# Interleaving the Conformer's front and back generators by estimated cost instead of in turn

## The chip, the cores and the metric

The kernel runs on the 8 cores of one Trainium2 chip. Each core has five engines with a queue of their own, which run in the order in which the program was written and wait for one another by semaphores: TensorE (PE, matmuls), VectorE (DVE), ScalarE (ACT), GpSimd (POOL) and SyncE (SP, which issues DMA). The metric is the device time of the slowest core in microseconds, as the median of several executions. The cores don't talk to one another; each has one prompt of 2048 tokens and 16 samples of one token.

## What is computed

A trunk of two layers with residual connections. Layer 0 is gated linear attention beside a short convolution; layer 1, the one that the change touches, is a Conformer convolution module of width 1024. Cut to that layer:

```python
def odd_layer(h, buf, w_in, b_in, w_dw, b_dw, ln_g, ln_b, w_out, b_out):
    a, a_gate, z = jnp.split(h @ w_in + b_in, 3, axis=-1)
    u = a * jax.nn.sigmoid(a_gate)
    y, new_buf = causal_dwconv(u, buf, w_dw)          # depthwise, width 31
    y = jax.nn.silu(layernorm(y + b_dw, ln_g, ln_b)) * jax.nn.silu(z)
    return y @ w_out + b_out, new_buf
...
    x = x + out
return rmsnorm(x, final_norm_g), ...
```

## The kernel before

The program has three stages, one after the other: A (the attention), B (the short convolution) and C (the Conformer module, from about 1.22 ms on). Stages A and B are not touched. Stage C does the 16 samples first, and then the prompt in eight tiles of 256 tokens (NT). The work of one tile is written as two Python generators. Their `yield`s cut it into pieces, and the engines' queues hold the pieces in the order in which `mergeC` lets the generators run.

`frontC` of a tile, in pieces: two pieces that scale 128 tokens by their RMS norm (xnC, on VectorE) and transpose them into h1T on TensorE. Then for each of eight blocks c of 128 channels three pieces:

- the gate: Sigmoid on ScalarE (sgb), the load of the 31 diagonal matrices of this block's taps (dgr, 992 KB, from SyncE's queue, two buffers), the product uc on VectorE, and the 16 projection matmuls of the next block (h1T,Wic; none after the eighth block). It reads both halves of a PSUM bank and then frees it;
- the convolution: 31 matmuls (uc,dgr) into one PSUM bank;
- the statistics: ScalarE reads the bank twice (yc with the bias, yst with its square), GpSimd copies yc into the other half of yst, and one matmul of 512 columns (yst,onesdiv) adds to the sums of the layer norm.

`backC` of a tile, in 15 pieces: one piece b0 that turns the sums into mean and rstd; eight pieces Z0 to Z7 (two VectorE operations, 8 matmuls for z, two Silu on ScalarE and a product ycT on GpSimd); then for each half s of 128 tokens two pieces O (the bias matmul boutb and 8 matmuls of Woc, and the addition to the residual on VectorE), and a finishing piece fin: two Square operations over the finished rows on ScalarE, Ln and Exp on ScalarE for the RMS norm, the scaled result on VectorE, and the store of y (512 KB) from SyncE's queue:

```python
P.stt(resid[ti][:ntok, :], resid[ti][:ntok, :], rstd2[:ntok, :], fgbc[:ntok, :], ALU.mult, ALU.mult)
...
P.dma("sp", D["y"][ti * 128:(ti + 1) * 128, :], resid[ti].all())
...
```

The front of tile 0 runs alone. Then `mergeC(frontC(Tc + 1), backC(Tc))` runs seven times, and last the back of tile 7 alone. Before the change `mergeC` takes a piece of each generator in turn. The front has 26 pieces and the back 15, so that the back is used up when the front still has eleven to go. There is no other planner: the order of pieces is the order in each queue. All PSUM tiles come from a ring of eight banks (`ring.get`), of which three are held during a tile. The waits before an instruction are worked out from what it reads and writes.

Of the kernel before, what the change touches and what calls it, by code (L numbers as in the profile page):

```python
# [257 lines left out]
def build_nc(stop_after=None, debug_resid=False):  # L258
    nc = bass.Bass("TRN2", target_bir_lowering=False)
    D = {}  # L260
    with ExitStack() as es:
# [527 lines left out]
        with ExitStack() as esC:  # L789
# [32 lines left out]
            def frontC(Tc, sample, C):  # L822
# [4 lines left out]
                for s in range(nsub):  # L827
                    ti = 16 if sample else Tc * nsub + s
                    P.ts("dve", xnC[:ntok, :], resid[ti][:ntok, :], rstd1[:ntok, ti:ti + 1], ALU.mult)
                    transposes_to(lambda: h1T[:, :, s * 128:s * 128 + ntok], xnC, ntok, 8, identb, e="dve")  # L830
                    yield
                if sample:
                    sccb, bT, ucs, ufs = C["sccb"], C["bT"], C["ucs"], C["ufs"]
                    P.dma("sp", D["ccs"][:, 0:29, :], D["scc"][:, 1:30, :])
# [19 lines left out]
                for c in range(8):  # L854
                    pab = nxt
                    pa, pag = pab[:, 0:N], pab[:, 256:256 + N]
                    sgc = sgb[c % 2]
                    P.act(sgc[:, :N], pag, AF.Sigmoid, bias=smalls["binc"][:, 8 + c:9 + c])
                    dgt = dgr[dgi[0] % 2]
                    dgi[0] += 1  # L860
                    if not dg_built[0]:
                        for j in range(31):
                            P.ts("dve", dgt[:, j, :], identb.all(), smalls["wdT"][:, c, j:j + 1], ALU.mult)
                        P.dma("act", D["dgd"][c].re("p (j q) -> p j q", j=31), dgt.all())
                    else:
                        P.dma("sp", dgt.all(), D["dgd"][c].re("p (j q) -> p j q", j=31))
                    if not sample:
                        P.stt(uc[c][:, 30:30 + NT], pa, smalls["binc"][:, c:c + 1], sgc[:, :N], ALU.add, ALU.mult)
                        if last:
                            P.stt(ufl[:, c, :], pab[:, NT - 30:NT], smalls["binc"][:, c:c + 1], sgc[:, NT - 30:NT],  # L870
                                  ALU.add, ALU.mult)
                    else:
                        P.stt(ufs[:, c, :], pa, smalls["binc"][:, c:c + 1], sgc[:, :N], ALU.add, ALU.mult)
                        P.copy("dve", ucs[:, c, :], ufs[:, c, :])
                    ring.release(pab)
                    if c + 1 < 8:
                        nxt = proj_c(c + 1)
                    yield
                    py = ring.get()
                    if not sample:  # L880
                        for j in range(31):
                            P.mm(py[:, :N], dgt[:, j, :], uc[c][:, j:j + NT], start=(j == 0), stop=(j == 30))
                        if not last:
                            P.copy("pool", uc[c][:, 0:30], uc[c][:, NT:NT + 30])
                    else:
                        for j in range(30):
                            P.mm(py[:, :N], dgt[:, j, :], bT[:, c, :].re("p (s j) -> p j s", j=30)[:, j, :],
                                 start=(j == 0), stop=False)
                        P.mm(py[:, :N], dgt[:, 30, :], ucs[:, c, :], start=False, stop=True)
                    yield  # L890
                    ys = yst[c % 2]
                    P.act(yc[:, c, :N], py[:, :N], AF.Identity, bias=smalls["bdw"][:, c:c + 1])
                    P.act(ys[:, 1, :], py[:, :N], AF.Square, bias=smalls["bdw"][:, c:c + 1])
                    P.copy("pool", ys[:, 0, :], yc[:, c, :N])
                    P.mm(pst[:, 0:2 * N], onesdiv.all(), ys.all().re("p a n -> p (a n)"), start=(c == 0), stop=(c == 7))
                    yield
                dg_built[0] = True
                FRC[(Tc, sample)] = pst

            def backC(Tc, sample, C):  # L900
# [12 lines left out]
                P.copy("act", prs, var[:, :N])  # L913
                P.stt(nmr, mean, -1.0, var[:, :N], ALU.mult, ALU.mult)
                ring.release(pst)
                yield
                for c in range(8):
                    P.tt("dve", dd[c % 2][:, :N], yc[:, c, :N], prs, ALU.mult)
                    P.tt("dve", t2[c % 2][:, :N], dd[c % 2][:, :N], nmr, ALU.add)
# [5 lines left out]
                          bias=smalls["lnb"][:, c:c + 1])  # L925
                    P.act(szc[c % 2][:, :N], pz[:, :N], AF.Silu, bias=smalls["binc"][:, 16 + c:17 + c])
                    P.tt("pool", ycT[:, c, :N], sl[c % 2][:, :N], szc[c % 2][:, :N], ALU.mult)
                    yield
                ring.release(prn)
                for s in range(nsub):  # L930
                    ti = 16 if sample else Tc * nsub + s
                    for n in range(2):
                        pout = ring.get()
                        P.mm(pout[:ntok, :], onesb[0:1, :ntok], boutb[0:1, n * 512:(n + 1) * 512], start=True, stop=False)
                        for c in range(8):
# [1 line left out]
                                 start=False, stop=(c == 7))  # L937
                        P.tt("dve", resid[ti][:ntok, n * 512:(n + 1) * 512], pout[:ntok, :],
                             resid[ti][:ntok, n * 512:(n + 1) * 512], ALU.add)
                        yield  # L940
                    for n in range(2):
                        P.act(ring.get()[:ntok, :], resid[ti][:ntok, n * 512:(n + 1) * 512], AF.Square,
                              accum_out=ssq2h[:ntok, n:n + 1])
# [4 lines left out]
                        P.dma("sp", D["ys"].all(), resid[ti][:ntok, :])  # L948
                    else:
                        P.dma("sp", D["y"][ti * 128:(ti + 1) * 128, :], resid[ti].all())  # L950
                    yield
                if sample:
                    ufs, usTc = C["ufs"], C["usTc"]
                    for half in range(2):
# [16 lines left out]
                        "szc": [P.sbuf("szc%d" % i, [128, N], F32, esx) for i in range(2)],  # L971
                        "ycT": P.sbuf("ycT", [128, 8, N], BF16, esx)}

            def mergeC(*gens):
                gens = [g for g in gens if g is not None]
                while gens:
                    for g in list(gens):
                        try:
                            next(g)
                        except StopIteration:  # L980
                            gens.remove(g)

            with ExitStack() as esCs:
                C = work_bufs(esCs, NS, 1)
# [106 lines left out]
```

How the kernel before makes its waits and increments, by code:

```python
    def _emit_waits(self, e, deps):  # L111
        for k, v in deps.items():
            if self.known[e].get(k, 0) >= v:
                continue
            self.eng[e].wait_ge(self.semobj[k], v)
            self.ninstr[e] += 1
            self.known[e][k] = v
# [29 lines left out]
    def op(self, e, fn, reads=(), writes=(), inc=True):  # L147
        reads = [r for r in reads if isinstance(r, View)]
        writes = [w for w in writes if isinstance(w, View)]
        self._emit_waits(e, self._deps(e, reads, writes))
        ins = fn()
        self.ninstr[e] += 1
        if inc:
            self.cnt[e] += 1
            ins.then_inc(self.semobj[e], 1)
            val = self.cnt[e]
        else:
            val = self.cnt[e] + 1
        self._record(e, val, reads, writes)
        return ins
# [1 line left out]
    def dma(self, q, out, in_, **kw):  # L162
# [4 lines left out]
        if getattr(out.buf, "is_dram", False) and not getattr(in_.buf, "is_dram", False):  # L167
            owner = in_.buf
        if owner.dsem is None:
            owner.dsem = "d%d_%s" % (self.nbuf, owner.name)
            self.nbuf += 1
            self.semobj[owner.dsem] = self.es.enter_context(self.nc.semaphore(owner.dsem))
        ins = self.eng[q].dma_start(out=out.ap, in_=in_.ap, **kw)
        self.ninstr[q] += 1
        owner.dcnt += 16
        self.dcnts[owner.dsem] = owner.dcnt
        ins.then_inc(self.semobj[owner.dsem], 16)
        self._record(owner.dsem, owner.dcnt, reads, writes)
        return ins
```

## Time and profile before

| | us |
|---|---|
| median of 3 runs | 2074.52 |
| the 3 runs | 2074.49, 2074.52, 2191.16 |
| the profiled execution, its own time | 2070.07 |
| its span on the slowest core (core 3) | 2068.2 |
| spans of the other cores | 2055.6 to 2062.8 |
| TensorE busy, share of the span | 1324.8, 64% |
| mean granted clock of TensorE | 0.85 of 2.4 GHz |

The profiled execution took 1.9 us more than the span of its slowest core, and 4.5 us less than the median. Times are from the start of the span. In a timeline a row is a merged run of like instructions; the bracket at its end says how long the engine stood idle before it and who released it. The granted clock is given as a share of 2.4 GHz.

### The profile page before, as it was taken

How to read it: one execution, taken by the hardware profiler on the slowest of the kernel's cores; microseconds unless marked ns; L12 is line 12 of the kernel's file. 1: busy time of each engine (PE TensorE's matmuls, PEld its weight loads, DVE VectorE, ACT ScalarE, POOL GpSimd, SP SyncE). 2: the span in 40 equal slices, each digit the busy share in tenths (PEclk: the TensorE clock that was granted, in tenths of full speed). 3: DMA queues.
4: the chain of work that ended last, by engine and by line, in shares of the span. 5: the costliest groups of instructions: out<-in, count | busy, mean ns of one | idle time of the engine just before them, and what ended most of it. 6: DMA issues, size and time to landing. Idle time of an engine off the chain costs nothing.

```text
span 2068.2 us, 28069 instructions; the slowest of 8 cores (2055.6 to 2068.2 us)
## 1 busy us (share of the span) xinstructions
PE 1324.8 (64%) x9448; PEld 876.8 (42%) x9448; DVE 635.4 (31%) x1655; ACT 666.3 (32%) x1375; POOL 162.8 (8%) x291
## 2 busy tenths in 40 slices
PE   0025777777765434999999121478687778768785
PEld 0012333333331112777777021256555555556553
DVE  1312333333333544333333546202222121212122
ACT  0054434444431111221222020215343443535343
POOL 1011111100000100000000000001011110101101
PEclk9999888888886555999999655699989989889898
DMA  9955665510002542000000722241332323142331
GB/s 203 146 51 52 52 74 47 61 21 1 1 11 91 187 156 102 1 1 1 1 1 1 217 76 94 70 151 53 127 96 103 112 87 119 60 139 71 129 104 39
DMA packets 103734, 160.67 MB, mean 78 GB/s; under 512 B 63610, under 2 KB 85147, under 8 KB 102281
## 3 DMA queue, kind: packets, MB, share of 16 engines
q1 hardware_dynamic: 28297, 115.04, 17.0%
q0 software_dynamic: 74144, 35.71, 13.7%
q10 hardware_dynamic: 1152, 8.13, 1.0%
q8 instruction: 78, 1.28, 0.2%
q14 instruction: 63, 0.52, 0.1%
HBM read 160.42 MB, written 46.60 MB: 100 GB/s over the span
## 4 chain that ended last, share of the span: by engine, by line
PE 51%; DVE 14%; ACT 13%; issue 10%; DMA 8%; POOL 2%; another core or an unknown queue 1%; DVEq 1%; SPq 1%; ACTq 0%; POOLq 0%
PE ps L193 48%; ACT L208 4%; DVE sb_dgr L216 3%; PE ps L197 3%; DMA sb_dgr<-dgd 3%; DMA sb_Wg_v<-w_in_a 2%; DMA sb_sccb<-scc 2%; ACT ps L208 2%; DVE sb_om L225 2%; DVE sb_snb L225 1%; ACT sb_sgh L208 1%; DVE sb_kms L216 1%; POOL sb_yst L233 1%; DVEq L115 1%
## 5 line engine op out<-in xcount | busy, mean ns | idle before, releaser
L193 PE MATMUL ps<-sb_uc,sb_dgr 128*128 128x256 bf16 x1984 | 243.9, 284 | 30.6 <-DMA sb_dgr<-dgd 27.3
L193 PE MATMUL ps<-sb_hT,sb_Wsc 128*128 128x256 bf16 (+1 forms) x2304 | 243.7, 263 | 4.8 <-DMA scs<-sb_sscb 4.8
L208 ACT ACT_TABLE_LOAD x134 | 171.9, 1283 | 210.1 <-DVE sb_t L221 67.0
L193 PE MATMUL ps<-sb_h1T,sb_Wic 128*128 128x256 bf16 (+1 forms) x1728 | 224.6, 291 | 19.2 <-DVE sb_uc L225 9.1
L193 PEld LDWEIGHTS ps<-sb_uc,sb_dgr 128*128 128x128 bf16 x1984 | 198.7, 101 | 70.4 <-issue 38.3
L193 PEld LDWEIGHTS ps<-sb_hT,sb_Wsc 128*128 128x128 bf16 x2304 | 208.5, 99 | 30.7 <-issue 5.1
L193 PEld LDWEIGHTS ps<-sb_h1T,sb_Wic 128*128 128x128 bf16 x1728 | 173.3, 109 | 65.4 <-issue 24.2
L221 DVE TENSOR_TENSOR sb_resid<-ps,sb_resid 128x512 f32<-128x512 f32 (+1 forms) x102 | 70.5, 691 | 262.7 <-PE ps L193 261.5
L225 DVE SCALAR_TENSOR_TENSOR sb_uc<-ps,sb_c_binc,sb_sgb 128x256 bf16<-128x256 f32 x64 | 30.9, 482 | 337.0 <-ACT sb_sgb L208 190.1
L208 ACT ACTIVATE sb_yc<-ps,sb_c_bdw 128x256 f32<-128x256 f32 (+1 forms) x72 | 32.4, 450 | 294.0 <-PE ps L193 263.0
L197 PE MATMUL ps<-sb_identb,sb_om 128*128 128x128 bf16 (+1 forms) x208 | 24.6, 292 | 156.7 <-DVE sb_om L216 129.3
L193 PE MATMUL ps<-sb_yst,sb_onesdiv 128*128 128x512 bf16 (+1 forms) x72 | 26.2, 364 | 100.2 <-POOL sb_yst L233 100.2
L193 PE MATMUL ps<-sb_Wg_v,sb_hT 128*128 128x512 bf16 (+1 forms) x272 | 89.5, 489 | 0.0
L197 PEld LDWEIGHTS ps<-sb_identb,sb_om 128*128 128x128 bf16 (+1 forms) x208 | 18.8, 133 | 163.0 <-issue 163.0
L208 ACT ACTIVATE ps<-sb_resid 128x512 f32<-128x512 f32 (+1 forms) x68 | 40.9, 601 | 132.3 <-DVE sb_resid L221 92.6
L193 PE MATMUL ps<-sb_Wot,sb_omTf 128*128 128x512 bf16 (+1 forms) x272 | 72.2, 414 | 1.5 <-DVE sb_omTf L233 1.5
L216 DVE TENSOR_SCALAR sb_dgr<-sb_identb,sb_c_wdT 128x128 bf16<-128x128 bf16 x248 | 63.2, 255 | 27.5 <-DVE sb_dgr L216 1.8
L193 PE MATMUL ps<-sb_Wob,sb_yT 128*128 128x512 bf16 (+1 forms) x272 | 63.0, 391 | 11.1 <-DVE sb_yT L221 11.1
L193 PE MATMUL ps<-sb_Woc,sb_ycT 128*128 128x512 bf16 (+1 forms) x272 | 66.8, 390 | 5.1 <-POOL sb_ycT L221 5.1
L197 PE MATMUL ps<-sb_identb,sb_xnC 128*128 128x128 bf16 (+1 forms) x136 | 13.7, 262 | 87.9 <-DVE sb_xnC L216 87.9
L208 ACT ACTIVATE sb_szb<-ps 128x256 f32<-128x256 f32 (+1 forms) x72 | 26.1, 362 | 134.1 <-PE ps L193 131.6
L221 POOL TENSOR_TENSOR sb_ycT<-sb_sl,sb_szc 128x256 bf16<-128x256 f32 (+1 forms) x72 | 48.1, 669 | 265.0 <-ACT sb_szc L208 202.5
(183 smaller groups left out, 1689.7 us busy)
## 6 DMA issues: line engine op xcount, KB each, us to landing
sb_dgr<-dgd SPq DMA_DIRECT2D x64, 992.0 KB, 5.6
sb_resid<-x SPq DMA_DIRECT2D x16, 512.0 KB, 26.5
wscd<-w_in_a POOLq DMA_DIRECT2D x32, 256.0 KB, 4.5
sb_s0b<-sgla SPq DMA_DIRECT2D x16, 512.0 KB, 4.4
glas<-sb_snb POOLq DMA_DIRECT2D x16, 512.0 KB, 5.0
sb_Wsc<-wscd SPq DMA_DIRECT2D x8, 1024.0 KB, 16.8
y<-sb_resid SPq DMA_DIRECT2D x16, 512.0 KB, 3.0
dgd<-sb_dgr ACTq DMA_DIRECT2D x8, 992.0 KB, 3.9
```

Of the source, the lines that this page charges most:

```text
L115: self.eng[e].wait_ge(self.semobj[k], v)
L193: return self.op("pe", lambda: self.nc.tensor.matmul(_ap(out), _ap(lhsT), _ap(rhs), start=start, stop=stop), reads=[lhsT, rhs], writes=[ou ...
L197: return self.op("pe", lambda: self.nc.tensor.transpose(_ap(out), _ap(in_), _ap(ident)), reads=[in_, ident], writes=[out], inc=inc)
L208: return self.op("act", lambda: self.nc.scalar.activation(out=_ap(out), in_=_ap(in_), func=func, scale=_ap(scale), **kw), reads=reads, wri ...
L216: return self.op(e, lambda: self.eng[e].tensor_scalar(out=_ap(out), in0=_ap(in0), scalar1=_ap(s1), scalar2=_ap(s2), op0=op0, **kw), reads= ...
L221: return self.op(e, lambda: self.eng[e].tensor_tensor(out=_ap(out), in0=_ap(in0), in1=_ap(in1), op=op), reads=[in0, in1], writes=[out])
L225: return self.op("dve", lambda: self.nc.vector.scalar_tensor_tensor(out=_ap(out), in0=_ap(in0), scalar=_ap(scalar), in1=_ap(in1), op0=op0, ...
L233: return self.op(e, lambda: self.eng[e].tensor_copy(out=_ap(out), in_=_ap(in_)), reads=[in_], writes=[out])
```

## The change

The `yield`s of `frontC` and `backC` now carry a number, an estimated cost in microseconds. `mergeC` keeps a clock for each generator, always runs the one whose clock is lower (the front if they are equal), and adds the cost of the piece to its clock. The costs add up to 56.2 for a front and 42.2 for a back. Where a single generator is given (the samples, the first front, the last back) the order stays as it was. No instruction is added, removed or resized.

```diff
@@ frontC
                     transposes_to(lambda: h1T[:, :, s * 128:s * 128 + ntok], xnC, ntok, 8, identb, e="dve")
-                    yield
+                    yield 2.5
...
                     if c + 1 < 8:
                         nxt = proj_c(c + 1)
-                    yield
+                    yield 1.7
...
                         P.mm(py[:, :N], dgt[:, 30, :], ucs[:, c, :], start=False, stop=True)
-                    yield
+                    yield 3.4
...
                     P.mm(pst[:, 0:2 * N], onesdiv.all(), ys.all().re("p a n -> p (a n)"), start=(c == 0), stop=(c == 7))
-                    yield
+                    yield 1.3
...
@@ backC
                 ring.release(pst)
-                yield
+                yield 3.0
...
                     P.tt("pool", ycT[:, c, :N], sl[c % 2][:, :N], szc[c % 2][:, :N], ALU.mult)
-                    yield
+                    yield 2.6
...
                             resid[ti][:ntok, n * 512:(n + 1) * 512], ALU.add)
-                        yield
+                        yield 2.6
...
                         P.dma("sp", D["y"][ti * 128:(ti + 1) * 128, :], resid[ti].all())
-                    yield
+                    yield 4.0
...
-            def mergeC(*gens):
+            def mergeC(*gens, skew=()):
                 gens = [g for g in gens if g is not None]
-                while gens:
-                    for g in list(gens):
-                        try:
-                            next(g)
-                        except StopIteration:
-                            gens.remove(g)
+                clk = [0.0] * len(gens)
+                for i, v in enumerate(skew):
+                    if i < len(clk):
+                        clk[i] = v
+                alive = list(range(len(gens)))
+                while alive:
+                    i = min(alive, key=lambda k: clk[k])
+                    try:
+                        dt = next(gens[i])
+                        clk[i] += dt if dt else 1.0
+                    except StopIteration:
+                        alive.remove(i)
```

Below, gate1, conv1 and stat1 are the front's pieces of block 1 (gate1 holds the projection of block 2), and O00, O01, fin0, O10, O11, fin1 the back's last pieces. One merged tile runs in this order of pieces before:

```
xnC0 b0 xnC1 Z0 gate0 Z1 conv0 Z2 stat0 Z3 gate1 Z4 conv1 Z5 stat1 Z6 gate2 Z7 conv2 O00 stat2 O01 gate3 fin0
conv3 O10 stat3 O11 gate4 fin1 conv4 stat4 gate5 conv5 stat5 gate6 conv6 stat6 gate7 conv7 stat7
```

and in this order after the change:

```
xnC0 b0 xnC1 Z0 gate0 Z1 conv0 Z2 stat0 Z3 gate1 conv1 Z4 Z5 stat1 gate2 Z6 conv2 Z7 stat2 O00 gate3 conv3 O01
fin0 stat3 gate4 conv4 O10 O11 stat4 gate5 fin1 conv5 stat5 gate6 conv6 stat6 gate7 conv7 stat7
```

All seven merged tiles have the same order. First place: TensorE's queue in the first merged tile, around conv2 and conv3. Before, from the 32 matmuls of Z6, gate2 and Z7 ahead of conv2:

```order
L193 MATMUL ps<-sb_h1T,sb_Wic 128x256 x32
L193 MATMUL ps<-sb_uc,sb_dgr 128x256 x31
L193 MATMUL ps<-sb_boutb,sb_onesb 128x512
L193 MATMUL ps<-sb_Woc,sb_ycT 128x512 x8
L193 MATMUL ps<-sb_yst,sb_onesdiv 128x512
L193 MATMUL ps<-sb_boutb,sb_onesb 128x512
L193 MATMUL ps<-sb_Woc,sb_ycT 128x512 x8
L193 MATMUL ps<-sb_h1T,sb_Wic 128x256 x16
L193 MATMUL ps<-sb_uc,sb_dgr 128x256 x31
L193 MATMUL ps<-sb_boutb,sb_onesb 128x512
L193 MATMUL ps<-sb_Woc,sb_ycT 128x512 x8
L193 MATMUL ps<-sb_yst,sb_onesdiv 128x512
```

With the change, from the 24 matmuls of gate2 and Z6 ahead of conv2 to the projection of gate4:

```order
L193 MATMUL ps<-sb_h1T,sb_Wic 128x256 x24
L193 MATMUL ps<-sb_uc,sb_dgr 128x256 x31
L193 MATMUL ps<-sb_h1T,sb_Wic 128x256 x8
L193 MATMUL ps<-sb_yst,sb_onesdiv 128x512
L193 MATMUL ps<-sb_boutb,sb_onesb 128x512
L193 MATMUL ps<-sb_Woc,sb_ycT 128x512 x8
L193 MATMUL ps<-sb_h1T,sb_Wic 128x256 x16
L193 MATMUL ps<-sb_uc,sb_dgr 128x256 x31
L193 MATMUL ps<-sb_boutb,sb_onesb 128x512
L193 MATMUL ps<-sb_Woc,sb_ycT 128x512 x8
L193 MATMUL ps<-sb_yst,sb_onesdiv 128x512
L193 MATMUL ps<-sb_h1T,sb_Wic 128x256 x16
```

Between conv2 and its statistics matmul there stood the 9 matmuls of O00; now the 8 matmuls of Z7 stand there. Conv3 stood behind O01 and gate3, with O10 between it and its statistics matmul; now O01 stands behind conv3, and the statistics matmul behind O01. The piece fin0 has nothing on TensorE. On ScalarE its two Square, Ln and Exp stand directly ahead of yc and yst of block 3 in both kernels.

Second place: SyncE's queue around the stores of y in the first merged tile (dgr0 and dgr1 are the two tap buffers; the even blocks use dgr0). Before:

```order
L173 DMA y<-sb1_resid0 128x1024
L173 DMA sb132_dgr0<-dgd 128x3968
L173 DMA y<-sb2_resid1 128x1024
L173 DMA sb133_dgr1<-dgd 128x3968
L173 DMA sb132_dgr0<-dgd 128x3968
L173 DMA sb133_dgr1<-dgd 128x3968
```

With the change:

```order
L173 DMA y<-sb1_resid0 128x1024
L173 DMA sb132_dgr0<-dgd 128x3968
L173 DMA sb133_dgr1<-dgd 128x3968
L173 DMA y<-sb2_resid1 128x1024
L173 DMA sb132_dgr0<-dgd 128x3968
L173 DMA sb133_dgr1<-dgd 128x3968
```

The load for block 5 (the first one of dgr1 here) stood behind the store of fin1 and now stands ahead of it; the store of fin1 now stands ahead of the load for block 6. The load for block 4 stands behind the store of fin0 in both.

Third place: TensorE's queue in the same tile, from conv4 to conv6. Before:

```order
L193 MATMUL ps<-sb_h1T,sb_Wic 128x256 x16
L193 MATMUL ps<-sb_uc,sb_dgr 128x256 x31
L193 MATMUL ps<-sb_yst,sb_onesdiv 128x512
L193 MATMUL ps<-sb_h1T,sb_Wic 128x256 x16
L193 MATMUL ps<-sb_uc,sb_dgr 128x256 x31
L193 MATMUL ps<-sb_yst,sb_onesdiv 128x512
L193 MATMUL ps<-sb_h1T,sb_Wic 128x256 x16
```

With the change:

```order
L193 MATMUL ps<-sb_uc,sb_dgr 128x256 x31
L193 MATMUL ps<-sb_boutb,sb_onesb 128x512
L193 MATMUL ps<-sb_Woc,sb_ycT 128x512 x8
L193 MATMUL ps<-sb_boutb,sb_onesb 128x512
L193 MATMUL ps<-sb_Woc,sb_ycT 128x512 x8
L193 MATMUL ps<-sb_yst,sb_onesdiv 128x512
L193 MATMUL ps<-sb_h1T,sb_Wic 128x256 x16
L193 MATMUL ps<-sb_uc,sb_dgr 128x256 x31
L193 MATMUL ps<-sb_yst,sb_onesdiv 128x512
L193 MATMUL ps<-sb_h1T,sb_Wic 128x256 x16
```

The 18 matmuls of O10 and O11 now stand between conv4 and its statistics matmul. Behind them everything is the front's in both.

## Rows read from the trace of the kernel before

**Rows 1.** The page of the profile: its first line and part 1.

```profile
span 2068.2 us, 28069 instructions; the slowest of 8 cores (2055.6 to 2068.2 us)
...
PE 1324.8 (64%) x9448; PEld 876.8 (42%) x9448; DVE 635.4 (31%) x1655; ACT 666.3 (32%) x1375; POOL 162.8 (8%) x291
```

**Rows 2.** Windows of the seven merged tiles, second statistics matmul to eighth convolution.

```profile
core 3: us, PE busy (x) PEld busy (x) DVE busy (x) ACT busy (x) POOL busy (x), PEclk, DMA share, GB/s
1424.57:1474.42 49.85, 40.16 (x294) 28.64 (x295) 9.28 (x17) 21.11 (x38) 5.24 (x12) 0.97 0.34 117
...
1699.84:1752.68 52.84, 41.30 (x293) 29.09 (x294) 9.27 (x17) 21.12 (x38) 5.23 (x12) 0.94 0.33 110
...
sum 361.91, PE 292.24 PEld 206.00 DVE 65.68 ACT 147.84 POOL 34.86; mean PE 41.75 PEld 29.43 DVE 9.38 ACT 21.12 POOL 4.98
```

**Rows 3.** The same seven windows, TensorE's convolution matmuls alone.

```profile
sum 361.91, PE 137.42; mean PE 19.63
```

**Rows 4.** Waits of TensorE, 1400 to 2029 us: us in total, times, longest us.

```profile
PE ps L193 <- POOL sb_yst L233: 77.5, 42, 2.3
PE ps L197 <- DVE sb_xnC L216: 32.6, 6, 5.4
PE ps L193 <- DMA sb_dgr<-dgd: 27.3, 13, 4.9
PE ps L193 <- DVE sb_uc L225: 9.6, 12, 1.6
PE ps L193 <- DVE sb_ssq L221: 1.5, 1, 1.5
```

**Rows 5.** Timeline of TensorE: start us, us, instruction, [idle before it <- releaser].

```profile
1542.80 6.13 PE L193 MATMUL ps<-sb_uc,sb_dgr 128*128 128x256 bf16 x31 [3.80 <-DMA sb_dgr<-dgd]
...
1687.30 0.38 PE L193 MATMUL ps<-sb_yst,sb_onesdiv 128*128 128x512 bf16 x1 [2.04 <-POOL sb_yst L233]
...
1710.83 0.38 PE L193 MATMUL ps<-sb_yst,sb_onesdiv 128*128 128x512 bf16 x1
1711.14 0.39 PE L193 MATMUL ps<-sb_boutb,sb_onesb 1*128 1x512 bf16 x1
...
1713.20 1.91 PE L193 MATMUL ps<-sb_h1T,sb_Wic 128*128 128x256 bf16 x16
1714.94 3.56 PE L193 MATMUL ps<-sb_uc,sb_dgr 128*128 128x256 bf16 x31
...
1720.49 0.38 PE L193 MATMUL ps<-sb_yst,sb_onesdiv 128*128 128x512 bf16 x1
...
1722.86 1.91 PE L193 MATMUL ps<-sb_h1T,sb_Wic 128*128 128x256 bf16 x16
1726.21 3.56 PE L193 MATMUL ps<-sb_uc,sb_dgr 128*128 128x256 bf16 x31 [1.44 <-DMA sb_dgr<-dgd]
1731.44 0.38 PE L193 MATMUL ps<-sb_yst,sb_onesdiv 128*128 128x512 bf16 x1 [1.67 <-POOL sb_yst L233]
...
1736.85 6.37 PE L193 MATMUL ps<-sb_uc,sb_dgr 128*128 128x256 bf16 x31 [3.29 <-DMA sb_dgr<-dgd]
1744.95 0.38 PE L193 MATMUL ps<-sb_yst,sb_onesdiv 128*128 128x512 bf16 x1 [1.73 <-POOL sb_yst L233]
```

**Rows 6.** Windows of two convolutions: us, PE busy (count), granted clock, DMA share, GB/s.

```profile
1714.94:1718.40 3.46, 3.46 (x33) 1.00 0.00 0
1736.85:1742.00 5.15, 5.15 (x25) 0.50 0.18 76
```

**Rows 7.** Timeline of ScalarE in the same tile.

```profile
1717.94 0.20 ACT L208 ACTIVATE sb_rstd<-sb_rstd 128x1 f32<-128x1 f32 x1
...
1743.43 0.47 ACT L208 ACTIVATE sb_yc<-ps,sb_c_bdw 128x256 f32<-128x256 f32 x1 [10.89 <-PE ps L193]
```

**Rows 8.** Timeline of SyncE's queue in two tiles.

```profile
1534.38 0.32 SPq L173 DMA_DIRECT2D sb_dgr<-dgd  x1
...
1720.14 0.32 SPq L173 DMA_DIRECT2D sb_dgr<-dgd  x1
...
1730.48 1.15 SPq L173 DMA_DIRECT2D sb_dgr<-dgd  x2
```

## Prediction

> **What bounds the kernel now.** I read first where the change acts: seven merged tiles of stage C, some 90 us each (1424.57 to 1699.84 is three of them [rows 2]) of a span of 2068.2 us [rows 1]. Everything else keeps its order, so a gain or a loss is seven times what one tile gains or loses. Then I read the windows. The stretch from the second statistics matmul to the eighth convolution holds all that moves behind stat1. It lasts 361.91 us in seven tiles, 51.70 each, and TensorE is busy for 41.75 of them [rows 2]. VectorE has 9.38 and ScalarE 21.12. TensorE sets the pace, but it stands still for a fifth of the time, and a change of order can only act on those waits. In the list of waits the reader sees for whom: 77.5 us for the copy into yst, 32.6 for xnC at the tile's start, 27.3 for the tap loads dgr, 9.6 for uc [rows 4]. The timeline of one tile says where each sits [rows 5]. Last come ScalarE and SyncE, since these queues run in order too [rows 7, 8].
>
> **The pattern of a wait.** After a convolution the statistics matmul needs yc, yst and the copy. With nothing between, TensorE waits 1.67 us (the row at 1731.44) [rows 5]. With 8 matmuls of a Z piece between, it waits 2.04 (1687.30), because Z's own Silu stands ahead of yc on ScalarE and has to wait for those matmuls. With an O piece between, it waits not at all (1710.83, 1720.49): O has nothing on ScalarE, and its 2.05 us (1711.14 to 1713.20) cover the chain. So it matters which back piece lands behind a convolution, more than how evenly they are spread.
>
> **The change, piece by piece, per merged tile.** The start up to stat1 keeps its waits: xnC behind b0 is in the same order, stat0 keeps Z2. Ahead of conv1 the uc wait only moves from Z4 to conv1, and two Z pieces behind conv1 cost the same 2.04 as one, since only the last one's Silu is late.
>
> 1. Stat2 loses O00 and gets Z7: 0 becomes 2.04. **+2.0**
>
> 2. Stat3. Before, O01 ran ahead of gate3 and conv3, so that fin0 on ScalarE had 1.74 + 3.5 us of matmuls as cover. Now O01 is the last thing ahead of stat3, and fin0 stands on ScalarE between it and yc3. I call e the moment when TensorE could go on after O01; in this tile e = 1713.20 [rows 5]. The Exp of fin0 ended at 1717.94 + 0.20 = e + 4.94 [rows 7]. Then come 0.10 to the next instruction and 1.52 from the start of yc to the statistics matmul (1743.43 to 1744.95) [rows 5, 7]: stat3 at e + 6.56. The 2.05 of O01 itself lie before e and hide nothing. **+6.6**
>
> 3. Conv4 waits for its load, which stands on SyncE behind the store of fin0. The load was issued at 1720.14 = e + 6.94 and conv4 began at 1726.21, 6.07 later [rows 8, 5]: e + 13.0. TensorE is ready for it at e + 6.56 + 0.21 + 1.74 = e + 8.5 (stat3 and gate4). **+4.5**. Items 2 and 3 end together: were stat3 earlier, conv4 would still begin at e + 13.0.
>
> 4. Conv6. The store of fin1 now stands ahead of the load for block 6. With f for the moment after O11 (1722.86), that load is issued at 1730.48 = f + 7.6, and its convolution began at 1736.85 = f + 14.0 [rows 8, 5]. Conv4, whose buffer it needs, is over before f, so only the store holds it. TensorE after f now has stat4 0.21, gate5 1.74, conv5 with stat5 5.44 (1726.21 to 1731.44, and 0.21), gate6 1.74: ready at f + 9.1. **+4.9**
>
> 5. What goes: the load waits of before, 27.3 + 1.5 us [rows 4]. I count the 1.5 put down to ssq as a load, since the operation named is small and that wait is conv4's. 28.8 / 7 = **−4.1**. Conv5's load now goes out ahead of fin1's store, directly behind conv4's. The load at 1730.48 also had another one directly behind it (x2) and came after 6.37 against 6.07, so a follower costs it little [rows 8].
>
> 6. Stat4 has O10 and O11 in front: **−1.7** (1731.44) [rows 5].
>
> 7. The second uc wait, Z7's for its PSUM bank ahead of conv2, goes: Z6 and gate2 lie between now. All uc waits make 9.6 us over two places of seven tiles, 0.69 each [rows 4]: **−0.7**.
>
> 8. The clock. A convolution is 31 matmuls in 3.56 us at a granted clock of 1.00 (2.4 GHz), and 6.37 us at 0.50 (1.2 GHz) behind a load wait of 3.29 [rows 5, 6]; behind 3.80 it took 6.13 (1542.80). Behind 1.44 it stayed at 3.56. Conv4 now comes behind 6.6 and 4.5 us of idling and conv6 behind 4.9, so both cost 6.13 − 3.56 = 2.57 more. Of that kind the windows already have 137.42 / 7 − 5 × 3.56 = 1.83 [rows 3]. 5.14 − 1.83 = **+3.3**
>
> On this item the Trainium skill, "TensorE: Matmul & The Clock Gate", section "HAM oscillation — how this bites in real kernels", says that a loop which waits long for DMA falls to the half clock and pays for it in every pass, not once. The trace agrees in its direction. By that rule the seven tiles pay alike, which the sum has; without it the sum is 80 instead of 104.
>
> Sum: 2.0 + 6.6 + 4.5 + 4.9 − 4.1 − 1.7 − 0.7 + 3.3 = 14.8 us a tile, **104 us** in seven. The profiled execution took 2070.07, and would take 2174. It lay 4.5 under the median of 2074.52; on the median that is **2178**.
>
> **Bounds of the uncertain terms.** Issue to start of the convolution is 6.07 in this tile, and 8.42 where it took longest (1534.38 to 1542.80) [rows 8, 5]. I take this tile's, as its two values are close. At 8.42 items 3 and 4 grow by 2.35 and 2.05, in seven tiles by 31: 2209. Item 7 lies between 0 and 1.6 (the longest) [rows 4], ±6 us. Item 8 could be 0 above what is there now: −23. Nothing else leaves the path.
>
> On ScalarE's table load the Trainium skill, "ScalarE: Activation LUTs", section "What ACT_TABLE_LOAD costs", counts a drain beside the load, 2.66 us in all. By that each fin would hold ScalarE some 1.4 us longer, and the estimate would be about 20 us higher. Item 2 is read from the end of O01 to the end of Exp with the load inside, so the trace decides here and the term stays.
>
> **The rivals.**
>
> Light clock: the half clock isn't paid beyond today's. Waits alone are 11.5 a tile, 80 us: **2155**. For it: a wait of 1.44 us left the clock alone [rows 5]. Against it: both waits of over 3.2 shown here were followed by the half clock.
>
> One load only: conv6's wait doesn't come, because something else has slowed TensorE behind f by then. 14.8 − 4.9 − 2.6 = 7.3, 51 us: **2126**. For it: half clock and waits hide one another. Against it: only 9.1 us of work lie between f and conv6, and the store and load need 14.0.
>
> No change: loads come in time in spite of the stores. Then 2.0 + 6.6 − 4.1 − 1.7 − 0.7 − 1.8 = 0.3 a tile: **2077**. That needs conv4's load 4.5 us earlier, and in the order it stands behind the store, which stands behind the whole of fin0.
>
> Faster: the finishing chain is out of the way. If fin0 were done within the cover it has, neither stat3 nor conv4 nor conv6 would wait, and the gain of the better spread remains: 2.0 − 4.1 − 1.7 − 0.7 − 1.8 = −6.3 a tile, −44 us: **2030**. The point from which it decides: conv4 would be due 0.21 + 1.74 us after e, and its load takes 6.07, so fin0's store would have to be out some 4 us before e. By the rows it goes out after e + 4.94, when Exp ends. It could come only if I misread which piece ScalarE has ahead of yc3. That the change doesn't do what it says can be left out: the order shows the pieces moved in all seven tiles.
>
> **How the numbers follow.** Forecast with its bounds (2160, with item 7 at its far end and half of the light clock, to 2209): 0.60. Light clock: 0.18. One load only: 0.09. No change: 0.07. Faster: 0.06. A measurement of this kernel can tell about 2% (41 us) from no change. Slower by over 2%, above 2116: the first three, 0.87. Within 2%: 0.07. Faster: 0.06. The range runs from 2125, which takes in the third case, to 2208; it leaves out 0.13 below and a little above. The likeliest time is 2178.
>
> **What the changed profile would show.** Right, if in each merged tile TensorE has a wait of about 6.5 us ahead of the fourth statistics matmul, put down to yst; then one of about 4.5 ahead of conv4 and one of about 5 ahead of conv6, put down to dgr; conv4 and conv6 of 6.1 us with a granted clock near 0.5; no wait ahead of the fifth statistics matmul and conv5; 2.04 ahead of the third. The window of rows 2 then lasts 66 us instead of 51.70. Wrong, if the wait ahead of stat3 is under 2 us: then ScalarE's order isn't what I took it for. Wrong in size, if conv6 finds its load there, or if the convolutions behind the waits stay at 3.56.

## The result, and the profile after

The changed kernel takes 2174.63 us (median of 8 runs) against 2073.71 (10 runs of the kernel before). The ratio is 1.0492, with a 95% interval of 1.0467 to 1.0516: 102 us slower (0.0492 × 2073.71), where 104 were forecast. The medians take in a few executions that were slower on one half of the chip, while the ratio compares undisturbed executions alone, so the two medians differ by 101.

The first line of the page and its part 1, of the changed kernel. The profiled execution took 2180.56 us. Its slowest core is core 7, and the spans of the cores lie further apart than before [rows 1]:

```profile
span 2178.7 us, 28035 instructions; the slowest of 8 cores (2146.2 to 2178.7 us)
...
PE 1358.4 (62%) x9448; PEld 890.2 (41%) x9448; DVE 634.5 (29%) x1655; ACT 665.7 (31%) x1375; POOL 162.6 (7%) x291
```

The windows of the seven merged tiles, from the second statistics matmul to the start of the eighth convolution as in [rows 2]; the third tile and the sum (columns as there):

```profile
1634.58:1701.75 67.17, 43.70 (x293) 30.33 (x294) 10.02 (x19) 20.78 (x39) 5.25 (x12) 0.85 0.27 82
...
sum 471.16, PE 322.40 PEld 218.40 DVE 70.91 ACT 145.01 POOL 35.16; mean PE 46.06 PEld 31.20 DVE 10.13 ACT 20.72 POOL 5.02
```

The same windows, the convolution matmuls alone [rows 3]:

```profile
sum 471.16, PE 152.44; mean PE 21.78
```

The stretch lasts 471.16 us in place of 361.91, or 67.3 a tile in place of 51.7: +109.2. The two spans differ by 110.5, so everything is in this stretch. The waits of TensorE over the same part of the program [rows 4]:

```profile
PE ps L193 <- POOL sb_yst L233: 126.0, 49, 6.6
PE ps L193 <- DMA sb_dgr<-dgd: 63.7, 14, 6.3
PE ps L197 <- DVE sb_xnC L216: 32.6, 6, 5.5
PE ps L193 <- DVE sb_uc L225: 4.4, 7, 1.6
```

The reader sees that xnC has not moved, that the waits for yst have grown by 48.5 us and the waits for the loads by 34.9 (from 27.3 + 1.5), and that uc has fallen. The timeline of TensorE in the third merged tile says where [rows 5]:

```profile
1643.88 0.38 PE L193 MATMUL ps<-sb_yst,sb_onesdiv 128*128 128x512 bf16 x1 [2.04 <-POOL sb_yst L233]
...
1644.51 1.90 PE L193 MATMUL ps<-sb_Woc,sb_ycT 128*128 128x512 bf16 x8
...
1651.80 1.90 PE L193 MATMUL ps<-sb_Woc,sb_ycT 128*128 128x512 bf16 x8
1660.27 0.59 PE L193 MATMUL ps<-sb_yst,sb_onesdiv 128*128 128x512 bf16 x1 [6.57 <-POOL sb_yst L233]
1660.65 3.31 PE L193 MATMUL ps<-sb_h1T,sb_Wic 128*128 128x256 bf16 x16
1669.35 5.68 PE L193 MATMUL ps<-sb_uc,sb_dgr 128*128 128x256 bf16 x31 [5.39 <-DMA sb_dgr<-dgd]
...
1679.17 0.38 PE L193 MATMUL ps<-sb_yst,sb_onesdiv 128*128 128x512 bf16 x1
...
1681.13 3.56 PE L193 MATMUL ps<-sb_uc,sb_dgr 128*128 128x256 bf16 x31
...
1694.44 5.10 PE L193 MATMUL ps<-sb_uc,sb_dgr 128*128 128x256 bf16 x31 [5.96 <-DMA sb_dgr<-dgd]
```

and ScalarE [rows 7] and SyncE's queue [rows 8] beside it:

```profile
1656.60 1.28 ACT L208 ACT_TABLE_LOAD   x1 [0.34 <-DVE sb_ssq L221]
...
1658.28 0.20 ACT L208 ACTIVATE sb_rstd<-sb_rstd 128x1 f32<-128x1 f32 x1
1658.42 0.47 ACT L208 ACTIVATE sb_yc<-ps,sb_c_bdw 128x256 f32<-128x256 f32 x1
```

```profile
1660.00 0.34 SPq L173 DMA_DIRECT2D y<-sb_resid  x1
1660.48 1.14 SPq L173 DMA_DIRECT2D sb_dgr<-dgd  x2
1685.88 0.34 SPq L173 DMA_DIRECT2D y<-sb_resid  x1
1686.37 13.57 SPq L173 DMA_DIRECT2D sb_dgr<-dgd  x3
```

TensorE could go on behind O01 at 1653.54 (1.74 us after its eight matmuls began, as in the tile that the prediction read); this is the moment e of the prediction. The last Exp of fin0 ended at 1658.48, and yc of block 3 came directly behind it. The statistics matmul stood at 1660.27, after 6.57 us of idling. Conv4's load went out at 1660.48, behind the store, and conv4 began at 1669.35. Conv6's went out at 1686.37, again behind a store, and conv6 began at 1694.44 after a wait of 5.96.

### The profile page after: what moved, and what is told of

Read it like the earlier page. It is cut to its first block, busy times and chain, and to the rows that moved or that the text cites. A ratio compares the mean times of both kernels' runs of the same rounds, so it can differ in the third digit from the quotient of the medians.

```text
span 2178.7 us, 28035 instructions; the slowest of 8 cores (2146.2 to 2178.7 us)
## 1 busy us (share of the span) xinstructions
PE 1358.4 (62%) x9448; PEld 890.2 (41%) x9448; DVE 634.5 (29%) x1655; ACT 665.7 (31%) x1375; POOL 162.6 (7%) x291
## 3 DMA queue, kind: packets, MB, share of 16 engines
q8 instruction: 78, 1.28, 0.2%
## 4 chain that ended last, share of the span: by engine, by line
PE 49%; DVE 14%; ACT 13%; DMA 10%; issue 9%; POOL 2%; another core or an unknown queue 1%; DVEq 1%; SPq 1%; ACTq 0%; POOLq 0%
PE ps L193 47%; DMA sb_dgr<-dgd 5%; ACT L208 4%; DVE sb_dgr L216 3%; PE ps L197 2%; ACT ps L208 2%; DMA sb_Wg_v<-w_in_a 2%; DMA sb_sccb<-scc 2%; DVE sb_om L225 2%; DVE sb_snb L225 1%; DVE sb_Wsc L216 1%; DVE sb_resid L221 1%; DVE sb_resid L225 1%; ACT sb_sgh L208 1%
## 5 line engine op out<-in xcount | busy, mean ns | idle before, releaser
L193 PE MATMUL ps<-sb_uc,sb_dgr 128*128 128x256 bf16 x1984 | 258.9, 294 | 70.4 <-DMA sb_dgr<-dgd 63.7
L193 PEld LDWEIGHTS ps<-sb_uc,sb_dgr 128*128 128x128 bf16 x1984 | 205.3, 105 | 120.8 <-issue 80.6
L193 PE MATMUL ps<-sb_h1T,sb_Wic 128*128 128x256 bf16 (+1 forms) x1728 | 232.8, 298 | 8.9 <-DVE ps L225 6.3
L193 PEld LDWEIGHTS ps<-sb_h1T,sb_Wic 128*128 128x128 bf16 x1728 | 178.3, 112 | 57.4 <-issue 12.5
L193 PE MATMUL ps<-sb_Woc,sb_ycT 128*128 128x512 bf16 (+1 forms) x272 | 73.7, 420 | 5.2 <-POOL sb_ycT L221 5.2
L193 PEld LDWEIGHTS ps<-sb_yst,sb_onesdiv 128*128 128x128 bf16 x72 | 7.0, 97 | 165.9 <-issue 165.1
L193 PE MATMUL ps<-sb_Wob,sb_yT 128*128 128x512 bf16 (+1 forms) x272 | 61.4, 384 | 11.1 <-DVE sb_yT L221 11.1
```

Of the source, the lines that this page charges most:

```text
L193: return self.op("pe", lambda: self.nc.tensor.matmul(_ap(out), _ap(lhsT), _ap(rhs), start=start, stop=stop), reads=[lhsT, rhs], writes=[ou ...
```

## The experiments

All are edits of the changed kernel, in the names of pieces used above. An order of pieces other than the two was set by a string of turns that `mergeC` follows in the merged tiles; with the turns of the kernel before it gives that kernel's order. Each was timed against the kernel before on its own chip. E1 to E4 shared one chip, E5 to E8 another, E9 and E10 a third.

| | what | us | ratio to before | 95% |
|---|---|---|---|---|
| changed kernel | | 2174.63 | 1.0492 | 1.0467 to 1.0516 |
| E1 | fin0 behind stat3 | 2167.91 | 1.0481 | 1.0462 to 1.0501 |
| E2 | fin0 behind gate4 | 2077.65 | 1.0046 | 1.0027 to 1.0065 |
| E3 | stores later | 2096.61 | 1.0133 | 1.0114 to 1.0153 |
| E4 | filler matmuls | 2143.81 | 1.0361 | 1.0338 to 1.0383 |
| E5 | before, Z7 behind conv2 | 2092.45 | 1.0102 | 1.0086 to 1.0118 |
| E6 | before, stores later | 2034.43 | 0.9824 | 0.9808 to 0.9839 |
| E7 | before, three edits | 1988.07 | 0.9598 | 0.9581 to 0.9615 |
| E8 | by cost, the same three edits | 2048.35 | 0.9887 | 0.9865 to 0.9908 |
| E9 | before, two of the three | 1987.64 | 0.9612 | 0.9591 to 0.9633 |
| E10 | before, xnC1 ahead of b0 | 2071.53 | 1.0020 | 1.0002 to 1.0037 |

**E1: are stat3's wait and conv4's wait one cost or two?**

```diff
-... gate3 conv3 O01 fin0 stat3 gate4 conv4 ...
+... gate3 conv3 O01 stat3 fin0 gate4 conv4 ...
```

> The changed kernel with one swap in each merged tile: the piece fin0 behind stat3 instead of ahead of it, so that yc and yst of block 3 stand ahead of fin0 on ScalarE. My theory (both waits end with conv4's load, which stands behind fin0's store): the wait ahead of stat3 falls from 6.57 to nothing, the wait ahead of conv4 grows to about 11 us, and the time stays at the changed kernel's, ratio to before 1.045 to 1.050. Rival (ScalarE's chain is a cost by itself): the 7 x 6.57 = 46 us come back, about 2129 us, ratio 1.027.

Measured: 1.0481. The timeline of TensorE in one tile, and the waits over all of them:

```profile
1644.82 0.38 PE L193 MATMUL ps<-sb_yst,sb_onesdiv 128*128 128x512 bf16 x1
1645.03 1.91 PE L193 MATMUL ps<-sb_h1T,sb_Wic 128*128 128x256 bf16 x16
1659.17 6.28 PE L193 MATMUL ps<-sb_uc,sb_dgr 128*128 128x256 bf16 x31 [12.22 <-DMA sb_dgr<-dgd]
```

```profile
PE ps L193 <- DMA sb_dgr<-dgd: 115.4, 14, 13.1
PE ps L193 <- POOL sb_yst L233: 80.0, 42, 2.3
```

Stat3 stands at 1644.82 without a wait, and conv4 now waits 12.22 us. Conv4 waits between 11.2 and 13.1 us in all seven tiles. The waits for yst fall from 126.0 to 80.0, those for loads rise from 63.7 to 115.4, and the time stays. The two are one cost: what ends it is the load behind the store, as item 3 of the prediction had it. The rival, with 1.027, is out.

**E2: fin0 where both queues have gone past it.**

```diff
-... gate3 conv3 O01 fin0 stat3 gate4 conv4 O10 ...
+... gate3 conv3 O01 stat3 gate4 fin0 conv4 O10 ...
```

> The changed kernel with fin0 two pieces later in each merged tile, behind gate4: then conv4's load stands ahead of fin0's store on SyncE, and sgb of block 4 ahead of fin0 on ScalarE. My theory: no wait ahead of stat3 and none ahead of conv4; a small one of some 2 us ahead of conv5, whose load now stands behind the store; conv6's of 4 to 6 us stays. 6.6 + 4.3 + 1.9 of half clock - 2 = 10.8 us a tile, 75 in all: about 2100 us, ratio 1.010 to 1.016. Rival (the even spread itself is what costs, wherever fin0 stands): ratio stays above 1.035.

Measured: 1.0046, outside my 1.010 to 1.016, on the better side. Two places in the order give 92 us back ((1.0492 − 1.0046) × 2069), nearly the whole loss.

```profile
1718.31 0.38 PE L193 MATMUL ps<-sb_yst,sb_onesdiv 128*128 128x512 bf16 x1
...
1720.27 3.56 PE L193 MATMUL ps<-sb_uc,sb_dgr 128*128 128x256 bf16 x31
...
1731.04 3.56 PE L193 MATMUL ps<-sb_uc,sb_dgr 128*128 128x256 bf16 x31 [0.94 <-DMA sb_dgr<-dgd]
...
1742.91 6.09 PE L193 MATMUL ps<-sb_uc,sb_dgr 128*128 128x256 bf16 x31 [4.52 <-DMA sb_dgr<-dgd]
```

Stat3 (1718.31) and conv4 (1720.27) don't wait. Conv5 waits 0.94 us here and 1.2 on average, where I had expected 2, and it runs at the full clock. I had also not counted that gate4 comes back to the full clock, 1.5 us a tile. Conv6 still waits 4.52 and then takes 6.09. So the rival is out: the even spread as such doesn't cost the 102 us. Whether it would bring something isn't shown, since conv6 still stands behind a store here. The order by cost with fin0 behind gate4 and the stores late as well was not run.

**E3: the stores out of the loads' way.** Each store of y waits in a list until two more tap loads are issued:

```diff
                     if sample:
                         P.dma("sp", D["ys"].all(), resid[ti][:ntok, :])
+                    elif Tc + 1 < TOK // NT:
+                        late.append([2, ti])
                     else:
                         P.dma("sp", D["y"][ti * 128:(ti + 1) * 128, :], resid[ti].all())
...
                         P.dma("sp", dgt.all(), D["dgd"][c].re("p (j q) -> p j q", j=31))
+                    for it in list(late):
+                        it[0] -= 1
+                        if it[0] == 0:
+                            late.remove(it)
+                            P.dma("sp", D["y"][it[1] * 128:(it[1] + 1) * 128, :], resid[it[1]].all())
```

> The changed kernel, with each store of y in the merged tiles issued two tap loads later in SyncE's queue; all else as in the changed kernel. My theory (the loads are late because they stand behind the stores): the 64 us of waits for the tap loads go, conv6 runs at the full clock, the 6.57 us ahead of stat3 stay and the projections behind them show their half clock. About -65 to -75 us: 2100 to 2110 us, ratio 1.013 to 1.018. Rival (the loads are late for want of data rate): most of the waits come back ahead of other convolutions, ratio above 1.035.

Measured: 1.0133, inside the range given. No wait for a load is left in the merged tiles:

```profile
1641.39 0.59 PE L193 MATMUL ps<-sb_yst,sb_onesdiv 128*128 128x512 bf16 x1 [6.57 <-POOL sb_yst L233]
1641.77 3.21 PE L193 MATMUL ps<-sb_h1T,sb_Wic 128*128 128x256 bf16 x16
1644.82 3.56 PE L193 MATMUL ps<-sb_uc,sb_dgr 128*128 128x256 bf16 x31
...
1661.67 3.56 PE L193 MATMUL ps<-sb_uc,sb_dgr 128*128 128x256 bf16 x31
```

The 6.57 us ahead of stat3 stay, the 16 projections behind it take 3.21 us at the half clock instead of 1.91, and conv4 and conv6 (1661.67) follow without a wait in 3.56 us. Issued with no store just ahead of them, the loads of blocks 4 to 6 landed after 4.8 us on average on this core. The loads were late for their place in the queue. Their data rate holds nobody up once they start in time, so the rival is out.

**E4: the clock.** Matmuls whose result nobody reads fill the idle stretches. The added work is no part of the reference.

```diff
+                    if c == 3 and 0 < Tc:
+                        filler(52)
                     P.mm(pst[:, 0:2 * N], onesdiv.all(), ...)
...
+                    if c in (4, 6) and 0 < Tc:
+                        filler(24 if c == 4 else 30)
                     py = ring.get()
```

> The changed kernel with matmuls of no use in the places where TensorE idles in a merged tile: 52 ahead of stat3, 24 ahead of conv4 and 30 ahead of conv6 (some 5.8, 2.7 and 3.4 us at full clock), into a bank that is begun anew behind them. Their results are read by nobody. My theory (the half clock behind the waits is caused by idling and costs 1.7 to 2.3 us in each of two convolutions): conv4 and conv6 last 3.56 us, the end of the waits stays where it is, -20 to -30 us: about 2150 us, ratio 1.035 to 1.040. Rival (the clock is not worth anything here, or the added work delays): ratio 1.049 or more.

Measured: 1.0361, 27 us less than the changed kernel with 106 matmuls more in each tile. The timeline, and the window of conv4 (us, PE busy, granted clock, DMA share, GB/s):

```profile
1649.62 5.84 PE L193 MATMUL ps<-sb_Woc,sb_identb 128*128 128x256 bf16 x52
...
1658.31 2.78 PE L193 MATMUL ps<-sb_Woc,sb_identb 128*128 128x256 bf16 x24
1662.76 3.56 PE L193 MATMUL ps<-sb_uc,sb_dgr 128*128 128x256 bf16 x31 [1.67 <-DMA sb_dgr<-dgd]
...
1684.51 3.56 PE L193 MATMUL ps<-sb_uc,sb_dgr 128*128 128x256 bf16 x31 [1.46 <-DMA sb_dgr<-dgd]
```

```profile
1662.80:1666.20 3.40, 3.40 (x31) 1.00 0.29 119
```

Conv4 and conv6 take 3.56 us here, conv4 at a granted clock of 1.00, and so they do in six of the seven tiles; in the fifth, with 3.8 and 3.3 us of idling left ahead of them, they take 5.22 and 5.15. The filler didn't bring conv4 forward: from the start of conv3 to the start of conv4 the eight cores needed 19.14 us on average, against 19.07 in the changed kernel. What got shorter is the step from conv4 to conv5 (9.91 against 11.34) and from conv6 to conv7 (5.83 against 7.29). So the half clock behind the waits comes of TensorE's idling. By the times it is worth 27 / 7 = 3.9 us a tile, by the mean of the eight cores in the two profiled executions 3.3; the slowest core of the changed kernel also had the slowest loads of its execution, and part of the 3.9 lies there.

This is where the Trainium skill ("TensorE: Matmul & The Clock Gate", section "HAM oscillation — how this bites in real kernels") says that a loop which waits long for DMA pays in every pass. The trace agrees: in the changed kernel conv4 took 4.92 to 6.34 us and conv6 5.10 to 6.14 in every one of the seven tiles. Over the merged tiles the convolutions took 230.5 us there and 207.6 with the filler.

**E5: one part alone, a Z piece behind a convolution.**

```diff
-... Z6 gate2 Z7 conv2 O00 stat2 O01 gate3 fin0 ...
+... Z6 gate2 conv2 Z7 stat2 O00 O01 gate3 fin0 ...
```

> The kernel before, with one part of the change alone: in each merged tile Z7 stands behind conv2 and O00 behind stat2 (gate2 conv2 Z7 stat2 O00 O01 gate3 fin0), nothing else moved. My theory (a Z piece behind a convolution is no cover, since its Silu stands ahead of yc on ScalarE): 2.04 us of wait ahead of stat2 where there was none, less 0.5 to 0.7 of uc wait ahead of conv2: +9 to +11 us, ratio 1.004 to 1.006. Rival (8 matmuls cover as well as 9): ratio within 0.001 of 1.

Measured: 1.0102, 21 us, twice what I expected. The record of stat2's matmul is missing in this tile, so its wait shows at the next one:

```profile
1529.48 0.60 PE L193 MATMUL ps<-sb_boutb,sb_onesb 1*128 1x512 bf16 x1 [2.56 <-POOL sb_yst L233]
1530.02 3.03 PE L193 MATMUL ps<-sb_Woc,sb_ycT 128*128 128x512 bf16 x8
```

```profile
1530.00:1533.00 3.00, 3.00 (x10) 0.61 0.00 0
```

The wait is there, 2.56 us with the missing matmul in it. What I had not counted is the clock. Behind this third wait O00 has a granted clock of 0.61 on average, most of it at the lower level (1.2 GHz), and its eight matmuls take 3.03 us instead of 1.90. They take 2.93 to 3.55 in all seven tiles, and 1.90 in all seven of the kernel before. The group of these matmuls over the merged tiles, in the kernel before and in E5 (busy us, mean ns):

```profile
L193 PE MATMUL ps<-sb_Woc,sb_ycT 128*128 128x512 bf16 x256 | 60.8, 380 | 1.8 <-POOL sb_ycT L221 1.8
```

```profile
L193 PE MATMUL ps<-sb_Woc,sb_ycT 128*128 128x512 bf16 x248 | 68.8, 427 | 3.0 <-POOL sb_ycT L221 1.8 <-issue 1.1
```

47 ns more for each of 32 matmuls are 1.5 us a tile, 10.5 in seven. With 7 × 2.04 = 14.3 that makes 25. No uc wait went: with gate2 directly ahead of conv2, conv2 waits for uc itself, 1.6 us in three of the seven tiles. 21 were measured, 18 to 24 by the interval; from conv3 to conv7, where nothing was moved, the profiled execution was 0.6 us a tile shorter than before (mean of the eight cores), which is the rest.

**E6: the stores later in the order of before.**

> The kernel before in its own order, with each store of y in the merged tiles issued two tap loads later in SyncE's queue. My theory: the 28.8 us of waits ahead of conv4 and conv5 go, and most of the 12.8 us of half clock in the convolutions with them: -33 to -42 us, ratio 0.980 to 0.984. Rival (the loads are late for want of data rate): waits for loads come back elsewhere, ratio above 0.993.

Measured: 0.9824, as expected; the edit is E3's. No convolution waits for a load any more. At the full clock 56 convolutions would take 56 × 3.56 = 199.4 us, and the group measures 207.1 where it had 215.5 before (busy us, mean ns, idle before). The half clock has gone from conv4 and conv5 but for part of conv5 in two tiles; conv7 has it in four of the seven (5.22 us), behind the same waits of 1.7 to 2.0 us that leave it at 3.56 in the other three.

```profile
L193 PE MATMUL ps<-sb_uc,sb_dgr 128*128 128x256 bf16 x1736 | 207.1, 278 | 1.4 <-DVE sb_uc L225 0.3
```

```profile
1553.91 0.38 PE L193 MATMUL ps<-sb_yst,sb_onesdiv 128*128 128x512 bf16 x1 [1.73 <-POOL sb_yst L233]
1554.40 5.22 PE L193 MATMUL ps<-sb_uc,sb_dgr 128*128 128x256 bf16 x31
```

**E7, E9, E10: what the other waits were worth.** Two more edits: xnC1 ahead of b0, and the statistics matmul behind the next gate's projections, with yc, yst and the copy left in place:

```diff
-xnC0 b0 xnC1 Z0 ...
+xnC0 xnC1 b0 Z0 ...
...
-                    P.mm(pst[:, 0:2 * N], onesdiv.all(), ..., start=(c == 0), stop=(c == 7))
+                    if c < 6 and not sample:
+                        owed.append(stat_mm)
+                    else:
+                        stat_mm()
...
                         nxt = proj_c(c + 1)
+                    while owed:
+                        owed.pop()()
```

> The kernel before in its own order with three edits: stores of y two tap loads later; xnC1 ahead of b0; and the statistics matmuls of blocks 0 to 5 behind the next gate's projections instead of ahead of that gate (yc, yst and the copy stay where they are). Each takes a wait of the list away: some 35 to 40 us of loads and half clock, 3.8 x 7 = 27 of xnC, and 7 x 7.5 + 10 = 62 of the waits for yst. Expected about -125 us: 1945 to 1960 us, ratio 0.940 to 0.950. If the waits only move to uc (whose chain is the next one due), less than half of it: ratio above 0.965.

Measured: 0.9598, 84 us off; I had expected 112 to 127. E6 gave 38 of them alone, so the two further edits brought 46, where I had counted 27 + 62 = 89. The waits show where the rest went:

```profile
PE ps L193 <- DVE sb_uc L225: 63.1, 25, 5.0
PE ps L193 <- POOL sb_yst L233: 23.8, 14, 1.7
...
PE ps L197 <- DVE sb_xnC L216: 9.6, 6, 1.6
```

The waits for yst fell from 77.5 to 23.8, but those for uc rose from 9.6 to 63.1. With the statistics wait gone, the chain from sgb to uc is due next, as the expectation named it. Part of what was gained isn't in the waits at all: the projections (h1T,Wic) took 276 ns each on average in place of 306, since more of them ran at the full clock. The longest wait is ahead of conv0, and it brings the half clock:

```profile
1637.07 5.61 PE L193 MATMUL ps<-sb_uc,sb_dgr 128*128 128x256 bf16 x31 [5.04 <-DVE sb_uc L225]
```

> The kernel before in its own order with two of the three edits: stores of y two tap loads later, statistics matmuls of blocks 0 to 5 behind the next gate's projections; xnC1 again behind b0. In the run with all three, TensorE gained 5.4 - 1.6 = 3.8 us ahead of the transposes and then waited 5.0 us for uc ahead of conv0, which stands behind b0's chain on ScalarE, and ran conv0 at the half clock (5.6 us). So my theory is that the third edit lost some 3 us a tile: without it about 20 us less than with it, 1965 to 1975 us, ratio 0.949 to 0.954. Rival (the edit was worth its 3.8 us and conv0's wait comes from elsewhere): ratio 0.970 or more.

> The kernel before with xnC1 ahead of b0 in each merged tile and nothing else. If the wait for xnC only turns into a wait for uc ahead of conv0: 1.6 + 5.0 and a conv0 at half clock in place of 5.4 + 0.4 and the projections at half clock, so between no change and +3 us a tile, ratio 1.000 to 1.010. Rival (the 3.8 us are a gain): ratio 0.987.

E9 (the stores and the statistics matmul later, without the edit of xnC) gave 0.9612 and E10 (that edit alone, in the order of before) 1.0020. E9's expectation missed: I took the edit of xnC for a loss of 20 us, and it is worth nothing either way (E7 and E9 differ within their intervals). What I had missed is that the half clock is paid in both: with the edit in conv0 (5.07 to 5.68 us in six tiles), without it in conv1 (4.29 to 5.22 in all seven). E10 says the same of the edit alone, at the low end of what was expected:

```profile
PE ps L193 <- DVE sb_uc L225: 38.5, 17, 5.0
...
PE ps L197 <- DVE sb_xnC L216: 9.6, 6, 1.6
```

The wait for xnC falls from 32.6 to 9.6, and the wait for uc rises from 9.6 to 38.5.

**E8: does the order matter once the loads are in time?**

> The same three edits in the order of the changed kernel. My theory (fin0 stands ahead of yc3 on ScalarE whatever the loads do; its statistics matmul now has gate4's 1.74 us as cover, and gate4's own sgb comes behind fin0): the order still costs 3 to 5 us a tile, 20 to 35 us more than in turn, ratio 0.952 to 0.965. Rival (once the loads are on time the order by cost is as good or better): ratio equal to or below that of the same edits in turn.

Measured: 0.9887 against 0.9598 in turn. With all three edits the order by cost still loses 60 us against the order in turn, more than the 20 to 35 expected. One tile:

```profile
1602.04 1.89 PE L193 MATMUL ps<-sb_Woc,sb_ycT 128*128 128x512 bf16 x8 [1.38 <-POOL sb_ycT L221]
...
1618.02 0.59 PE L193 MATMUL ps<-sb_yst,sb_onesdiv 128*128 128x512 bf16 x1 [4.83 <-POOL sb_yst L233]
1619.59 5.08 PE L193 MATMUL ps<-sb_uc,sb_dgr 128*128 128x256 bf16 x31 [0.99 <-DVE sb_uc L225]
```

Stat3 waits 4.83 us although gate4's projections now stand ahead of it, since ScalarE is in fin0. Conv4 behind it runs at the half clock (5.08). New to me is the wait of 1.38 for ycT ahead of the matmuls of Woc in O00: Z7 stands directly ahead of it once stat2 has moved away. Against E7, on the slowest cores, the waits for yst are 37.6 us longer (61.4 and 23.8) and those for ycT 8.6, those for uc 11.0 shorter, and the convolutions take 14.6 us more; that is 50 of the 60. The longer waits stand where this order puts fin0 and Z7.

## Why the prediction was right

The mechanism held, and so did the size, the latter with some luck: in items 2, 3 and 4 errors cancelled, and the clock's term was short. The terms can be checked one by one. The measured values are those of the slowest core, per merged tile:

| item | predicted | measured |
|---|---|---|
| 1, 2, 6: waits for yst | 2.04 + 6.56 − 1.67 = 6.93 | 48.5 / 7 = 6.93 |
| 3, 4, 5: waits for loads | 4.5 + 4.9 − 4.1 = 5.3 | 34.9 / 7 = 4.99 |
| 7: uc | −0.69 | from 10.7 to 5.4 with the last tile's: −0.76 |
| 8: convolutions at half clock | 3.3 | (152.44 − 137.42) / 7 = 2.15 |
| other matmuls | 0 | 46.06 − 41.75 − 2.15 = 2.16 |
| sum | 14.8 | 15.5; by the windows 109.25 / 7 = 15.6 |

- **Item 2** forecast 6.56, and the wait was 6.57 us in each of the seven tiles (6.56 in one). The chain is the one forecast, but the hundredth is luck. By the prediction's own reckoning stat3 stood at e + 6.73 (1653.54 to 1660.27): Exp ended at e + 4.94 as forecast, and from there to stat3 it took 1.79 us where I had 1.62. The bracket counts its 6.57 from the modelled end of O01, which lies 0.16 behind e.
- **Items 3 and 4** agree in their sums only because two errors cancel. From issue to convolution I took 6.07 and 6.37 us. On this core the seven pairs of conv4 lie between 6.00 and 8.87, mean 7.75, those of conv6 between 6.23 and 8.73, mean 7.41. Against that, gate4 ran at the half clock behind stat3's wait (3.31 instead of 1.91), and this hid in the wait for the load. For conv6, the store went out 6.7 us behind O11 in the tile shown, where the trace before has 7.1. On the other seven cores the pairs are 6.2 to 6.8 us (conv4) and 6.2 to 7.0 (conv6) on average, near to what I took, and there conv4 waited only 2.8 to 3.3 us, not 4.5.
- **Item 5** said that a load directly behind costs its forerunner little. The trace after has two or more issued together behind both stores, and they took longer on core 7. The follower alone isn't the reason, since the other cores have the same queue: the waits for loads total 63.7 us on core 7 and 45.4 to 52.0 on the other seven in the same execution. What slowed core 7's loads stays open.
- **Item 8** was too big for the convolutions (4.92 to 6.34 us for conv4 and conv6, not 6.13 throughout) and had nothing for the other matmuls. The half clock falls on gate4 in every tile (3.13 to 3.62 us, not 1.91) and on O00 in four of the seven. The matmuls between stat1 and conv2 had it before too, so they add nothing. All told it was 4.3 where 3.3 stood, and E4 puts 3.3 to 3.9 on what filling three idle stretches takes away.
- **Item 1** alone was too small (E5: 3.0 us a tile, not 2.04), for the same reason: O00 behind it fell to the half clock.
- Of the **rivals**, light clock is out by the convolutions' 15.0 us more (152.44 − 137.42) and by E4, one load only by the 4.90 us that conv6 waited on average, no change and faster by the result. E1, E2 and E3 show why neither of the last two could come: ScalarE's queue and the store both wait for fin0.
- The Trainium skill's rule on table loads ("ScalarE: Activation LUTs", section "What ACT_TABLE_LOAD costs") would have lengthened item 2 by 1.4 us. The trace after doesn't show this drain: Ln began 0.01 us behind a load of 1.28 us, with 0.34 us of idling ahead of the load, and Exp ended at e + 4.94 as forecast without it.

## What to carry to other kernels

Spreading pieces evenly by their cost on the busiest engine says nothing about the queues that they also sit in. Before moving a piece, ask what it has on each engine and who is queued behind that: here a finishing piece with nothing on TensorE held TensorE for some 11 us a tile (6.57 ahead of stat3 and 4.20 ahead of conv4), through ScalarE and through a store ahead of a load. Two places in the order decided 4.5% of the run time (E2), and moving the stores behind the next loads was worth 1.8% in the old order (E6). When two waits of a chain end with the same event, as in E1, shortening the first one gives nothing.

## What the runs showed of the hardware that I had not expected

- TensorE's clock can fall behind several short waits as well as behind one long one. In E5, behind three waits of 2.0 to 2.4 us with matmuls between them (2.3 to 2.6 in brackets that take in a missing matmul), O00 took 2.93 to 3.55 us in all seven tiles (a granted clock of 0.61 in the one shown); in the kernel before, where the third wait was missing, it took 1.90 in all seven. But the waits don't settle it alone: in the changed kernel O00 also stands behind three waits of 2.0 to 2.3 us, and it ran at the full clock in three tiles (the row at 1644.51) and took 3.03 to 3.55 us in four. What tells them apart isn't shown.
- 106 useless matmuls a tile made the changed kernel 27 us faster (E4).
- Loads of 992 KB took 6.00 to 8.87 us from issue to use on one core of one execution, each with a store directly ahead and another load directly behind. With no store issued just ahead (E3, blocks 4 to 6) they landed after 4.8 us on average on the slowest core.
